# RG-LRU gates: both gates of a head in one 64-row matmul, two heads in the two row halves of the array, tanhs over 64 partitions

**Profile.** One profiled execution on the slowest core, in us unless ns is written; L12 is line 12 of the kernel. 1 busy time (PEld: TensorE's weight loads), 2 busy tenths in 40 slices (PEclk: granted clock), 3 DMA queues, 4 the chain that ended last, 5 costly groups with the idle time before them and its releaser, 6 DMA issues.

```text
span 4298.1 us, 75299 instructions; the slowest of 8 cores (4294.6 to 4298.1 us)
## 1 busy us (share of the span) xinstructions
PE 4244.9 (99%) x28704; PEld 2781.9 (65%) x28704; DVE 2581.4 (60%) x3278; ACT 1959.4 (46%) x2344; POOL 369.6 (9%) x903
## 2 busy tenths in 40 slices
PE   7999999999999999999999999999999999999999
PEld 4566666666666666666666666666666666666665
DVE  5566556647646655665764664665566466466565
ACT  5535534624633543552463364355346246335432
POOL 1100001100000000110000000111000000011000
PEclk9999999999999999999999999999999999999999
DMA  6675666565665666556665565656665656556675
GB/s 136 113 148 100 115 115 112 108 117 109 122 111 103 112 112 115 108 108 120 117 114 106 107 117 109 115 100 117 118 123 109 110 108 110 107 106 115 112 138 125
DMA packets 84784, 491.19 MB, mean 114 GB/s; under 512 B 12560, under 2 KB 23824, under 8 KB 39824
## 3 DMA queue, kind: packets, MB, share of 16 engines
q0 software_dynamic: 64944, 461.40, 59.3%
q1 hardware_dynamic: 18800, 24.23, 2.1%
q10 hardware_dynamic: 688, 0.76, 0.1%
HBM read 937.51 MB, written 12.97 MB: 221 GB/s over the span
## 4 chain that ended last, share of the span: by engine, by line
PE 93%; DVE 2%; ACT 2%; DMA 1%; issue 1%; SPq 0%; DVEq 0%; ACTq 0%; POOLq 0%; POOL 0%
PE psa L265 93%; DVE w L950 1%; DMA wmem<-W6r 1%; ACT L586 0%; DMA x_sb<-xT 0%; DMA wmem<-W1r 0%; ACT w L636 0%; DVE w L969 0%; ACT w L697 0%; DVE w L964 0%; PE psa L318 0%; ACT w L706 0%; ACT w L667 0%; DVE X L1004 0%; DVE w L985 0%
## 5 line engine op out<-in xcount | busy, mean ns | idle before, releaser
L265 PE MATMUL psa<-X,wmem 128*128 128x348 bf16 (+2 forms) x23744 | 3526.8, 310 | 15.0 <-DMA wmem<-W1r 9.6
L265 PEld LDWEIGHTS psa<-X,wmem 128*128 128x128 bf16 x23744 | 2298.4, 97 | 1222.7 <-issue 19.9
L265 PE MATMUL psa<-zz,wmem 128*128 128x346 bf16 (+1 forms) x4004 | 607.1, 310 | 2.5 <-ACT w L667 1.2
L265 PEld LDWEIGHTS psa<-zz,wmem 128*128 128x128 bf16 x4004 | 389.7, 98 | 203.8 <-issue 8.6
L819 ACT ACTIVATE w<-w 128x692 f32<-128x692 f32 (+1 forms) x264 | 206.6, 782 | 609.8 <-DVE w L1127 386.1
L586 ACT ACT_TABLE_LOAD x326 | 418.3, 1283 | 7.3 <-PEq L40 1.5
L1124 DVE SCALAR_TENSOR_TENSOR w<-psa,vecs_sb,w 128x692 f32<-128x692 f32 (+1 forms) x264 | 247.9, 939 | 178.0 <-ACT w L832 177.6
L1114 DVE TENSOR_TENSOR zz<-w,psa 128x692 bf16<-128x692 f32 (+1 forms) x264 | 231.4, 877 | 186.7 <-ACT w L819 183.9
L832 ACT ACTIVATE w<-psa,vecs_sb 128x692 f32<-128x692 f32 (+1 forms) x264 | 245.7, 931 | 163.2 <-PE psa L265 161.0
L950 DVE SCALAR_TENSOR_TENSOR w<-psa,vecs_sb,w 128x692 f32<-128x692 f32 (+1 forms) x288 | 270.4, 939 | 79.5 <-ACT w L636 58.5
L1067 DVE TENSOR_TENSOR w<-w,psa 128x692 f32<-128x692 f32 (+1 forms) x96 | 84.1, 876 | 388.1 <-PE psa L265 388.1
(11 more groups left out here) (116 smaller groups left out, 2437.8 us busy)
## 6 DMA issues: line engine op xcount, KB each, us to landing
wmem<-W5r POOLq DMA_DIRECT2D x132, 1024.0 KB, 9.4
wmem<-W1r POOLq DMA_DIRECT2D x95, 1280.0 KB, 11.6
wmem<-W2r POOLq DMA_DIRECT2D x96, 1024.0 KB, 8.8
wmem<-W6r POOLq DMA_DIRECT2D x91, 704.0 KB, 8.6
wmem<-W3r POOLq DMA_DIRECT2D x24, 1024.0 KB, 8.8
x_sb<-xT SPq DMA_DIRECT2D x2, 2768.0 KB, 28.3
yT<-x_sb SPq DMA_DIRECT2D x3, 1384.0 KB, 7.4
X<-W6r POOLq DMA_DIRECT2D x5, 704.0 KB, 16.1
```

The lines of the kernel that those rows point to most:

```text
L265: ins = t.matmul(psa[:, bank, 0:n], ws[k], xs[k], start=(start and k == 0), stop=(stop and k == len(ws) - 1))
```

**Timings so far.**

| what | value |
|---|---|
| time, median of 3 runs | 4312.24 us (4299.66 to 5055.85) |
| profiled execution | 4299.69 us |
| its span, slowest core (all eight: 4294.6 to 4298.1) | 4298.1 us |
| granted TensorE clock, mean | 0.997 |
| TensorE busy | 4244.9 us (99%), 28704 matmuls |
| VectorE busy | 2581.4 us (60%) |
| ScalarE busy | 1959.4 us (46%), of it 418.3 us in 326 table loads |
| GpSimd busy | 369.6 us (9%) |
| chain that ended last | TensorE 93%, VectorE 2%, ScalarE 2%, DMA 1%, issue 1% |
| gate matmuls (`psa<-xcb,rgw_sb`) | 384, 128x346 or 128x348 bf16 |

**Computes.**

```python
# per layer (DEPTH = 4), prompt (8 sequences of 16 + 2048 rows) and sample (128 rows of 1)
hn = _rmsnorm(x, norm_mix)
proj = hn @ w_in                        # (B,T,7168): gB, gC, ha, xr, gr, merge (2 x 1024)
conv_a, _ = _causal_dwconv(gC * ha, buf_a, conv_a_w)      # width 3
y_a = (gB * conv_a) @ w_a_out
xc = _causal_dwconv(xr, buf_b, conv_b_w)[0] + conv_b_b    # width 4
# _rg_lru: 16 heads of 64 channels, each with its own 64 x 64 matrices w_a[h], w_x[h]
xh = xc.reshape(bn, t, 16, 64)
r = sigmoid(einsum('bthi,hij->bthj', xh, w_a).reshape(bn, t, c) + b_a)
i = sigmoid(einsum('bthi,hij->bthj', xh, w_x).reshape(bn, t, c) + b_x)
log_a = -8.0 * r * softplus(-lam)
a = exp(log_a)
b = sqrt(-expm1(2.0 * log_a)) * (i * xc)                  # factor 1 at the first row of a sequence
h_t = a_t * h_{t-1} + b_t                                 # scan over the rows
y_b = (gelu(gr) * hs) @ w_b_out
x = x + (sigmoid(merge_A) * y_a + sigmoid(merge_B) * y_b) @ w_o
# ConvFFN
hf = _rmsnorm(x, norm_ffn)
x = x + (silu(_causal_dwconv(hf @ ffn_w_up, ...) + b) * (hf @ ffn_w_gate)) @ ffn_w_down
```

**Modification.** The weights of one head's two gates stand side by side, 64 rows by 128 columns, with no zeros. A step has four gate matmuls as before, each over 64 partitions of `xcb`: head 0 uses rows 0 to 63 of the array and writes the first bank pair, head 1 uses rows 64 to 127 and writes the second. In a bank, gate r lies on partitions 0 to 63 and gate i on 64 to 127. Each tanh becomes two instructions of 64 partitions, one for each head, which put the gate back on the head's partitions. One semaphore stands for all four matmuls, all four wait until both bank pairs are free, and the next step's gC projection waits for the last tanh instead of the first gate's.

```diff
-    rgw_d = din("rgw", [L, 128, 2, DC, 128])
+    rgw_d = din("rgw", [L, 128, DC, 128])
...
-        rgw = sbt("rgw_sb", [128, 2, DC, 128], BF16)
+        rgw = sbt("rgw_sb", [128, DC, 128], BF16)
...  # TensorE, front(c) of the next step, gC and ha projections
                         elif c > 0:
-                            t.wait_ge(a_tr, i)
+                            t.wait_ge(a_ti, i)
...
                         pair(1, ws(1), hn, w, p_gc)
-                        if U == 0:
-                            t.wait_ge(a_tr, i)
-                        elif c > 0:
+                        if U == 0 or c > 0:
                             t.wait_ge(a_ti, i)
...  # TensorE, gates(c)
                     t.wait_ge(a_xcb, i + 1)
-                    for lt in range(2):
-                        group(2 * GR(U) + lt, [rgw[:, 0, c, :]], [xcb[:, lt * w:(lt + 1) * w]], w, p_r if lt else None)
                     if U == 0:
                         t.wait_ge(a_gelu, i + 1)
                     else:
                         t.wait_ge(v_ua, i + 1)
+
                     for lt in range(2):
-                        group(2 * GR(U) + 2 + lt, [rgw[:, 1, c, :]], [xcb[:, lt * w:(lt + 1) * w]], w, p_i if lt else None)
+                        for h in range(2):
+                            hp = slice(64 * h, 64 * h + 64)
+                            ins = t.matmul(psa[:, 2 * GR(U) + 2 * h + lt, 0:w], rgw[hp, c, :],
+                                           xcb[hp, lt * w:(lt + 1) * w], start=True, stop=True)
+                    ins.then_inc(p_ri, 1)
...  # ScalarE, tanhs(c)
-                    a.wait_ge(p_r, i + 1)
+                    a.wait_ge(p_ri, i + 1)
...
-                    a.activation(v2(A[:, 0:n2]), PSP(GR(U), w), AF.Tanh, bias=hba[:, l, c:c + 1],
-                                 scale=0.5).then_inc(a_tr, 1)
-                    a.wait_ge(p_i, i + 1)
+                    H = [slice(0, 64), slice(64, 128)]
+                    for h in range(2):
+                        ins = a.activation(v2(A[H[h], 0:n2]), psa[0:64, 2 * GR(U) + 2 * h:2 * GR(U) + 2 * h + 2, 0:w],
+                                           AF.Tanh, bias=hba[H[h], l, c:c + 1], scale=0.5)
+                    ins.then_inc(a_tr, 1)
...
-                    a.activation(v2(B[:, 0:n2]), PSP(GR(U) + 1, w), AF.Tanh, bias=hbx[:, l, c:c + 1],
-                                 scale=0.5).then_inc(a_ti, 1)
+                    for h in range(2):
+                        ins = a.activation(v2(B[H[h], 0:n2]), psa[64:128, 2 * GR(U) + 2 * h:2 * GR(U) + 2 * h + 2, 0:w],
+                                           AF.Tanh, bias=hbx[H[h], l, c:c + 1], scale=0.5)
+                    ins.then_inc(a_ti, 1)
...  # host packing
-    rgw = np.zeros((L, 128, 2, 8, 128), f32)
+    rgw = np.zeros((L, 128, 8, 128), f32)
...
-                rgw[:, hh * 64:(hh + 1) * 64, wi, c, hh * 64:(hh + 1) * 64] = W[:, 2 * c + hh]
+                rgw[:, hh * 64:(hh + 1) * 64, c, wi * 64:(wi + 1) * 64] = W[:, 2 * c + hh]
```

More of the change, by code:

```diff
@@ L163, in build_nc @@
         p_xr, p_gc, p_ha, p_gr, p_gb = sem("p_xr"), sem("p_gc"), sem("p_ha"), sem("p_gr"), sem("p_gb")
-        p_r, p_i, p_dn, p_dh = sem("p_r"), sem("p_i"), sem("p_dn"), sem("p_dh")
+        p_ri, p_dn, p_dh = sem("p_ri"), sem("p_dn"), sem("p_dh")
         p_ma, p_mb, p_ya, p_yb = sem("p_ma"), sem("p_mb"), sem("p_ya"), sem("p_yb")
@@ L411, in merge_in @@
                     elif m == 1:
-                        t.wait_ge(a_tr if U == 0 else a_ti, N8 + 8)
+                        t.wait_ge(a_ti, N8 + 8)
                     else:
@@ L417, in merge_in @@
                         if U > 0:
-                            t.wait_ge(a_tr, N8 + 8)
+                            t.wait_ge(a_ti, N8 + 8)
                     elif m == 1:
@@ L650, in front2 @@
                     if c > 0:
-                        a.wait_ge(p_i, i)
+                        a.wait_ge(p_ri, i)
                     a.copy(xcb[:, 0:n2], xc[:, 0:n2]).then_inc(a_xcb, 1)
@@ L1379, in gpsimd_prog @@
                     if k == 4 and last and l + 1 < L:
-                        g_.wait_ge(p_i, N8 + 8)
+                        g_.wait_ge(p_ri, N8 + 8)
                         g_.dma_start(out=rgw[:], in_=rgw_d[l + 1]).then_inc(d_rg, 16)
```

**Predicted.** The prediction took TensorE to bound the first stage, with ScalarE off the path but not by much. It summed 33 + 8 + 4 - 18 = +27 us on 4300, so about 4326 us, range 4298 to 4356.

**After the run.** The kernel now needs 0.9% more time.

The median went from 4306.56 us (6 runs) to 4339.49 us (6 runs). Undisturbed runs against undisturbed runs give a ratio of 1.009, 95% interval 1.0066 to 1.0115: the kernel is 0.9% slower. The profiled execution went from 4299.69 to 4339.51 us. The predicted 4326 us was 13 us short, inside its range of 4298 to 4356.

The account below looks back on a forecast made before the run.

Parts of the forecast that it names:

- A tanh's time goes by its columns, not by its partitions: Recurrence gates: each gate's two tanh halves take 0.84 us each, so a step has 1.7 us more on ScalarE.
- ScalarE's extra 1.7 us: Ordinary steps: the added tanh time just fits into the 1.78 us ScalarE waits for TensorE before the next step's taps.
- some 4 us for steps with less slack: Ordinary steps where ScalarE has less slack: the added tanh time costs some 4 us in all.
- nearly the whole 1.7 us shows, 33 us in all: Steps 3 and 4, followed by only 22 down matmuls: 11 units x 2 x 1.5 = 33 us.
- Which wait ends last in those steps: The chain tanh, exp, root, taps, xcb, GeLU sets when the down matmuls of steps 4 and 5 may start.
- The overlapped row halves save 0.25 us in each of 74 ordinary steps: Gate matmuls, 0.75 us together: halves running at once save up to 0.37 us a step, counted as 74 x 0.25 = 18 us.
- Unit 0, without down matmuls to hide behind, loses about 8 us: Unit 0's 8 steps have no down matmuls to cover the added tanh time: about 8 us.
- the removed term: The saving from overlapped row halves of the gate matmuls: 18 us over 74 ordinary steps.
- the three that were added: Costs of ScalarE's added tanh time: 33 us in steps 3 and 4, 8 in unit 0, 4 in ordinary steps with less slack.

**Why the prediction was right, and where its sizes were off.**

The main cause, shown: cutting each tanh of the recurrence gates into two instructions of 64 partitions gives ScalarE 1.7 us more work in each step, and TensorE pays for it, in units 1 to 11, only in two of the eight steps of a unit, those that have half the down matmuls to hide behind (steps 3 and 4; the intervals from their gate matmuls to the next step's grew by 1.81 and 1.67 us). With the cut tanhs alone, and the gate matmuls as they were, the kernel took 4342.3 us against 4302.6 (ratio 1.0093, 1.0073 to 1.0113), as much as the full change lost (1.009). With the tanhs cut in those two steps only, 22 of 96, it took 4340.0 us, and a unit took 355.54 us as with all of them cut (355.53; 352.18 before).

Point by point:

- **A tanh's time goes by its columns, not by its partitions.** Right. Over 64 partitions and 692 columns a tanh takes 0.83 us, over 128 partitions 0.84 us. ScalarE's busy time rose from 1959.4 to 2121.4 us. The Trainium skill's page "ScalarE: Activation LUTs", section "What ACT_TABLE_LOAD costs", gives about 280 ns + 0.833 ns for each column with a bias pointer, which makes an estimate of 0.86 us for a tile of 128 partitions and 692 columns; the trace agrees within 0.02 us there.
- **In an ordinary step ScalarE's extra 1.7 us fit into its slack, just; some 4 us for steps with less slack.** Right, and closer than it sounds. Before, ScalarE stood idle for 1.78 to 2.06 us ahead of the next step's first copy in unit 2's ordinary steps; after, for 0 to 0.23 us. The intervals from one step's gates to the next one's are 18.76 us against 18.84, so these steps lost nothing. Of the intervals outside steps 3 and 4 only the one from step 5 to step 6 grew, by 0.11 us, 1 us over 11 units, in place of the 4 us allowed.
- **In steps 3 and 4, with 22 down matmuls in place of 44, nearly the whole 1.7 us shows, 33 us in all.** Right in mechanism, a little small. The two intervals grew by 1.81 and 1.67 us, which is 38 us over 11 units. The estimate took 1.5 us a step. All of the delay shows, because ScalarE was already late there before the change: it had no idle time between the last table load and the next step's first copy.
- **Which wait ends last in those steps.** The prediction named only the GeLU, which holds back the down projection. That was too narrow. The late chain (tanh, exponential, root, scan, half add, taps, cast, GeLU) reaches TensorE at three places. Over the kernel, the gr projection waits 19.4 us for the half add to the residual to free its bank, the gB projection 12.3 us for the last tap, and the down projection 8.3 us for the GeLU. They are links of the same chain: what is waited for at the first is not waited for again at the next, so they make up one delay of 1.7 to 1.8 us a step.
- **The overlapped row halves save 0.25 us in each of 74 ordinary steps, 18 us in all.** This is the term that was mis-sized, and the main reason why 4326 us was 13 us short. The prediction took up to half of 0.75 us as the saving, but 0.75 us is the run with the latency of its last matmul; before the change the down matmuls start 0.59 us after the first of the four gate matmuls, so that half of them is 0.29 us. The halves do overlap, and save that: with both heads' matmuls put into the same row half the ordinary step took 19.05 us in place of 18.76, 0.29 us more. The prediction took 0.12 us off its 0.37 us, naming the weight loads; the price of the other tile size is larger: going from 128-row matmuls to 64-row ones and back costs 0.21 us a step (19.05 against 18.84 us, no overlap in either), so that 0.08 us is left, some 5 us over the 66 ordinary steps of units 1 to 11 (the 74 of the prediction took unit 0 in). With the new matmuls and the tanhs left whole (the gates then land on wrong partitions, the work is the same) the kernel took 4298.9 us against 4302.6, ratio 0.999 (0.9979 to 1.0).
- **Unit 0, without down matmuls to hide behind, loses about 8 us.** Too large: it was 3.9 us longer in the profiled executions. The cut tanhs alone made it 0.9 us longer, the new matmuls alone 0.8 us, and with neither of them changed in this unit it was 0.9 us shorter, so that differences of 1 us say nothing here. The merged wait does show in this unit: the gate matmuls waited 7.6 us for the GeLU, where before they waited 4.3 us for it and 0.9 us for `xcb`. But TensorE also waits there for weights to arrive from memory, 8.9 us after and 9.8 us before, so how the 3.9 us are shared stays open.

The account from the traces: 38 us for the two intervals, 1 us for the one after them (5-6, 0.11 us), 4 us for unit 0, less 0.33 us a unit for the ordinary steps and 0.07 for the rest, 4 us: 39 us, of the 39.9 us by which the spans differ. The prediction had 33 + 8 + 4 - 18 = 27: the removed term was 13 to 14 us too large; the three that were added came to 45 us, about what was measured (43), by luck, since one was 5 us too small and the other two 7 us too large together.

What the change does with the waits, one semaphore for all four gate matmuls and gC's banks held until the last tanh, does not make a unit longer in units 1 to 11: with all of it in place and the tanhs whole, a unit takes 351.74 us against 352.18.

**What to carry to other kernels.**

Count an activation by its columns, not by its partitions: a tanh over 692 columns took 0.83 us on 64 partitions and 0.84 us on 128, so packing that halved the partitions of each tanh doubled ScalarE's time for the same data. Average slack says little: ScalarE was 46% busy, and 1.7 us more in each of 96 steps cost 38 us in the 22 steps where TensorE had half as many down matmuls, and next to nothing in the other 66 steps of units 1 to 11. So look for the shortest step of a stage before adding to a side engine. Small matmuls in two row halves pay only if there are enough of them in a row to cover the way into and out of the other tile size: here 0.21 us against a saving of 0.145 us a pair, so that two pairs gained 0.08 us and one pair would have lost (an estimate from these two numbers).

**What the runs showed of the hardware that was not expected.**

- Matmuls of 64 rows that stand between 128-row matmuls cost time beyond their columns: 0.60 us for four of 128 rows and 0.70 us for four of 64 rows in the same row half, and about 0.1 us more before the first. The weight load, which runs 0.14 us ahead of its matmul among 128-row matmuls, starts together with it at both borders, after 0.29 us in which no weights are loaded. This is what the Trainium skill's page "TensorEngine Tiling (Array Packing)", section "Tiling Modes", says: "Changing tiling mode (not just tile) drains the TensorE". The trace agrees, as far as weights are no longer loaded ahead across the border, with 0.21 us for the way in and out together.
- Two 64-row matmuls in different row halves run at the same time in full: 0.41 us in place of 0.70 us for four, so 0.29 us less, twice the 0.147 us that a matmul of 346 columns adds in a run of down matmuls. The Trainium skill's page "TensorE: Matmul & The Clock Gate", section "Part 3: Packing small matmuls — row/col tiling", says that small matmuls at different tile positions of the array run concurrently; the trace agrees.
- The four 64-row weight loads took 0.12 us together when they alternated between the row halves, and 0.41 us when they all went to the same half.
